# Three stages moved forward by one TensorE stage in the stage order of a two-branch decoder layer

**Trace summary.** How to read it: one execution, slowest core, us unless ns; L and a number is a source line. 1 busy time by engine, 2 the same in 40 slices (tenths; PEclk the granted TensorE clock), 3 DMA queues, 4 the chain that set the end, 5 groups by cost and what they waited for, 6 DMA issues and landing times.

```text
span 1282.8 us, 38863 instructions; the slowest of 8 cores (1263.9 to 1282.8 us)
## 1 busy us (share of the span) xinstructions
PE 1079.9 (84%) x16232; PEld 890.7 (69%) x16232; DVE 918.1 (72%) x1949; ACT 745.8 (58%) x1579; POOL 212.9 (17%) x319
## 2 busy tenths in 40 slices
PE   7795664887772798899999989999999989989965
PEld 7795553666641576688778778778778778868855
DVE  0010324545543689999999999999999999989864
ACT  1000112432232978888697887887877878856542
POOL 0001021445400013112102102102112101111200
PEclk9986676665686899999999999999999999998978
DMA  8999983997463464466576577477577558647564
GB/s 233 199 224 182 118 153 69 135 136 143 133 198 133 163 202 139 133 189 193 176 264 214 158 248 236 151 235 231 158 237 241 159 189 257 185 147 233 150 206 164
DMA packets 134699, 234.50 MB, mean 183 GB/s; under 512 B 42954, under 2 KB 44235, under 8 KB 133964
## 3 DMA queue, kind: packets, MB, share of 16 engines
q1 hardware_dynamic: 130560, 210.48, 54.0%
q0 software_dynamic: 1152, 18.12, 11.1%
q10 hardware_dynamic: 2812, 3.41, 0.9%
HBM read 236.37 MB, written 31.85 MB: 209 GB/s over the span
## 4 chain that ended last, share of the span: by engine, by line
PE 50%; DMA 17%; ACT 13%; DVE 13%; issue 5%; SPq 1%; POOL 1%; DVEq 0%; ACTq 0%; POOLq 0%
PE pv L171 33%; PE pa L171 17%; DMA sb_stg<-wblk 6%; DMA sb_wr<-wblk 3%; DMA sb_wf<-w_ada 3%; DMA sb_HsR<-S 2%; ACT sb_junk L157 1%; ACT sb_NN L157 1%; DMA wblk<-wblk_in 1%; ACT L157 1%; ACT sb_gt L157 1%; ACT sb_sg L157 1%; ACT sb_pv L157 1%; ACT sb_den L157 1%; ACT sb_sqy L157 1%
## 5 line engine op out<-in xcount | busy, mean ns | idle before, releaser
L171 PE MATMUL pv<-sb_hTp,sb_wr 128*128 128x256 bf16 x1984 | 235.8, 274 | 11.1 <-ACT sb_acc L157 3.6
L171 PEld LDWEIGHTS pv<-sb_hTp,sb_wr 128*128 128x128 bf16 x1984 | 189.9, 98 | 41.4 <-DVE sb_xp L136 4.5
L171 PE MATMUL pa<-sb_hTp,sb_wr 128*128 128x256 bf16 x1152 | 139.4, 276 | 5.7 <-ACT sb_Wp L157 1.3
L171 PEld LDWEIGHTS pa<-sb_hTp,sb_wr 128*128 128x128 bf16 x1152 | 109.7, 99 | 25.4 <-ACT sb_NN L157 2.5
L142 DVE SCALAR_TENSOR_TENSOR sb_acc<-sb_QKr,sb_pconv,sb_acc 128x256 f32<-128x256 f32 x192 | 104.6, 610 | 0.0
L171 PE MATMUL pv<-sb_sT,sb_wf 128*128 128x17 f32 x384 | 79.7, 366 | 8.5 <-DMA sb_wf<-w_ada 8.0
L171 PEld LDWEIGHTS pv<-sb_sT,sb_wf 128*128 128x128 f32 x384 | 79.3, 321 | 9.0 <-DMA sb_wf<-w_ada 8.4
L157 ACT ACT_TABLE_LOAD x62 | 79.5, 1283 | 2.5 <-PEq L3271 1.1
L157 ACT ACTIVATE sb_NN<-pa 128x512 bf16<-128x512 f32 (+1 forms) x110 | 58.6, 547 | 3.2 <-PE pa L171 3.2
L136 POOL TENSOR_TENSOR sb_Hm<-sb_Ht,sb_pLt 128x260 f32<-128x260 f32 x32 | 25.3, 790 | 208.2 <-DVE sb_Hp L136 208.2
L171 PE MATMUL pv<-sb_wr,sb_mg 128*128 128x256 bf16 x512 | 58.3, 273 | 1.6 <-DVE sb_mg L136 1.6
(11 more groups left out here) (567 smaller groups left out, 2855.1 us busy)
## 6 DMA issues: line engine op xcount, KB each, us to landing
sb_wr<-wblk SPq DMA_DIRECT2D x272, 512.0 KB, 4.7
wblk<-wblk_in POOLq DMA_DIRECT2D x34, 512.0 KB, 13.4
sb_stg<-wblk SPq DMA_DIRECT2D x34, 512.0 KB, 7.8
sb_wf<-w_ada SPq DMA_DIRECT2D x24, 512.0 KB, 10.1
sb_xh<-xall SPq DMA_DIRECT2D x16, 512.0 KB, 5.6
sb_xp<-xall SPq DMA_DIRECT2D x16, 512.0 KB, 4.6
y<-sb_xp SPq DMA_DIRECT2D x16, 512.0 KB, 3.1
sb_HsR<-S SPq DMA_DIRECT2D x8, 256.0 KB, 7.5
```

The source lines that it names most:

```text
L171: return self.carry(self.h.matmul(out, **kw))
```

**Old kernel.**

- time, median of 3 runs: 1293.9 us (1288.32 to 1355.15)
- profiled execution: 1283.8 us, its span 1282.8 us
- spans of the 8 cores: 1263.9 to 1282.8 us
- PE busy: 1079.9 us (84%)
- VectorE (DVE) busy: 918.1 us (72%)
- ScalarE (ACT) busy: 745.8 us (58%)
- GpSimd (POOL) busy: 212.9 us (17%)

**Computes.**

```python
p = h @ w_in                       # one input projection
p_shift, z_a, qk_pre, v_b, o_b, i_b, f_b, z_b, gl_a, gl_b = split_cols(p, IN_SIZES)
ps = p_shift + mu_shift * (prev - p_shift)          # prev: the row before, token shift
r, k, v, wl, al = split_cols(ps, SHIFT_SIZES)       # wl, al: 64 + 64 columns, the LoRA inputs
w = w0 + jnp.tanh(wl) @ w_decay2                    # data-dependent decay
a = sigmoid(a0 + al @ w_iclr2)
# branch A: RWKV-7 delta-rule state update over r, decay, k, v, kk, a  -> out_a
conv = conv_b + sum(buf[:, j:j + T] * conv_w[j] for j in range(CONV_W))   # 4 taps on q and k
q_b, k_b = jnp.split(silu(conv), 2, axis=-1)
# branch B: chunkwise mLSTM over q_b, k_b, v_b and two gates -> out_b
merged = sigmoid(gl_a) * (out_a @ w_up_a) + sigmoid(gl_b) * (out_b @ w_up_b)
x = x + ada_gate[:, None] * (merged @ w_out)        # then the final RMSNorm
```

**Change tried.** In the list of one section `wl:1` moves ahead of `A:0:1`, `qk:0:1` ahead of `mS:-1:1` and `cm:0:0`, and `qk:0:3` ahead of `L:3:1`. No stage is added, removed or altered; the other lines of the diff are the list wrapped anew. As every engine follows the list, the order changes on each engine that has a part in the two stages that trade places.

```diff
--- before.py
+++ after.py
@@ -1816,16 +1816,17 @@
 
 CHUNKED = ("A", "L", "T", "W", "U", "H", "Y", "T0", "Hb")
 SECTION = """
-mE:-1:1:0 Y:-2 T:-1:6 og:0:0 zb:0:0 zg:0:0 head:1:1 head:1:0 head:1:3 W:-1 A:0:0 T0:0 A:0:4 A:1:0 T0:1 A:1:2 A:0:2 mf:-1:0 A:0:1 wl:1 L:0:1 L:1:1
-mS:-1:1 cm:0:0 qk:0:1 bon:0:1 T:0:2 L:0:2 T:1:2 L:1:2 og:0:1 L:1:3 ct:0:1 m4:-1:0 U:-1 T:1:3 out:-2:0 T:0:3 A:0:3 out:-2:1 mb:-1:0
-H:-1 Hb:-1 m5:-1:0 m6:-1:0 fin:-2 L:0:3 cm:0:1 rkv:1:0:0 A:1:1 T:1:4 md:-1:1 mn:-1:1 Y:-1 T:0:4 sqy:-1:0 L:1:4 mf:-1:1 m4:-1:1 ii:0 ij:0 ik:0 il:0 sqy:-1:1
-L:0:4 var:-1:0 rkv:1:0:1 mu:-1:1 mb:-1:1 T:0:5 W:0 L:1:5 m5:-1:1 m6:-1:1 L:0:5 var:-1:1 zb:0:1 zg:0:1 sg:1:0 qk:0:2 A:2:2 T:1:5 T:0:6 ix:0 A:2:0 T0:2
-pre1:1:0 sc:1:0 post2:-1:0 oA:-1:0 gl:-1:0:0 sq:1:0 za:0:0 post2:-1:1 oA:-1:1 A:1:4 U:0 T:1:6 A:3:0 T0:3 L:2:1 gl:-1:0:1 rkv:1:0:2 kk:1:0 ct:0:2 gl:-1:1:1
-gl:-1:1:0 up:-1:0 mg:-1:0 H:0 Hb:0 A:2:1 ig:0 ih:0 im:0 in:0 id:0 A:1:3 za:0:1 cm:0:2 up:-1:1 mg:-1:1 L:3:1 qk:0:3 ip:0 if2:0 L:3:2 mc:0:0 L:2:2 tk:1:0 T:2:2 W:1 v:0
-L:2:3 mE:0:0:1 Y:0 ct:0:3 T:2:3 L:2:4 U:1 T:3:2 A:2:3 A:3:2 gl:-1:2:1 cm:0:3 pre2:1:0 ep:1:0 pre3:1:0 gl:-1:2:0 mw:0:0 norm:2
-T:2:4 L:2:5 qk:1:0 rkv:1:1:1 rkv:1:1:2 rkv:1:1:0 Y:1 H:1 Hb:1 A:2:4 L:3:3 sq:1:1 bon:1:0 T:3:3 if:1 up:-1:2 mg:-1:2 mE:0:0:0 kk:1:1 L:3:4 W:2
-T:2:5 T:3:4 mk:0:0 sg:1:1 ct:1:0 pre1:1:1 sc:1:1 tk:1:1 gl:-1:3:1 mS:0:0 gl:-1:3:0 head:2:2 T:2:6 ep:1:1 A:3:3 A:3:4 T:3:5 mn:0:0 mu:0:0
-mc:0:1 U:2 mk:0:1 up:-1:3 mg:-1:3 pre2:1:1 L:3:5 A:3:1 H:2 Hb:2 pre3:1:1 md:0:0 mw:0:1 mE:0:1:1
+mE:-1:1:0 Y:-2 T:-1:6 og:0:0 zb:0:0 zg:0:0 head:1:1 head:1:0 head:1:3 W:-1 A:0:0 T0:0 A:0:4 A:1:0 T0:1 A:1:2 A:0:2 mf:-1:0 wl:1 A:0:1 L:0:1
+L:1:1 qk:0:1 mS:-1:1 cm:0:0 bon:0:1 T:0:2 L:0:2 T:1:2 L:1:2 og:0:1 L:1:3 ct:0:1 m4:-1:0 U:-1 T:1:3 out:-2:0 T:0:3 A:0:3 out:-2:1 mb:-1:0
+H:-1 Hb:-1 m5:-1:0 m6:-1:0 fin:-2 L:0:3 cm:0:1 rkv:1:0:0 A:1:1 T:1:4 md:-1:1 mn:-1:1 Y:-1 T:0:4 sqy:-1:0 L:1:4 mf:-1:1 m4:-1:1 ii:0 ij:0
+ik:0 il:0 sqy:-1:1 L:0:4 var:-1:0 rkv:1:0:1 mu:-1:1 mb:-1:1 T:0:5 W:0 L:1:5 m5:-1:1 m6:-1:1 L:0:5 var:-1:1 zb:0:1 zg:0:1 sg:1:0 qk:0:2 A:2:2
+T:1:5 T:0:6 ix:0 A:2:0 T0:2 pre1:1:0 sc:1:0 post2:-1:0 oA:-1:0 gl:-1:0:0 sq:1:0 za:0:0 post2:-1:1 oA:-1:1 A:1:4 U:0 T:1:6 A:3:0 T0:3 L:2:1
+gl:-1:0:1 rkv:1:0:2 kk:1:0 ct:0:2 gl:-1:1:1 gl:-1:1:0 up:-1:0 mg:-1:0 H:0 Hb:0 A:2:1 ig:0 ih:0 im:0 in:0 id:0 A:1:3 za:0:1 cm:0:2 up:-1:1
+mg:-1:1 qk:0:3 L:3:1 ip:0 if2:0 L:3:2 mc:0:0 L:2:2 tk:1:0 T:2:2 W:1 v:0 L:2:3 mE:0:0:1 Y:0 ct:0:3 T:2:3 L:2:4 U:1 T:3:2 A:2:3 A:3:2
+gl:-1:2:1 cm:0:3 pre2:1:0 ep:1:0 pre3:1:0 gl:-1:2:0 mw:0:0 norm:2 T:2:4 L:2:5 qk:1:0 rkv:1:1:1 rkv:1:1:2 rkv:1:1:0 Y:1 H:1 Hb:1 A:2:4 L:3:3
+sq:1:1 bon:1:0 T:3:3 if:1 up:-1:2 mg:-1:2 mE:0:0:0 kk:1:1 L:3:4 W:2 T:2:5 T:3:4 mk:0:0 sg:1:1 ct:1:0 pre1:1:1 sc:1:1 tk:1:1 gl:-1:3:1 mS:0:0
+gl:-1:3:0 head:2:2 T:2:6 ep:1:1 A:3:3 A:3:4 T:3:5 mn:0:0 mu:0:0 mc:0:1 U:2 mk:0:1 up:-1:3 mg:-1:3 pre2:1:1 L:3:5 A:3:1 H:2 Hb:2 pre3:1:1
+md:0:0 mw:0:1 mE:0:1:1
 """.split()
```

**Forecast.** TensorE and VectorE were taken to bound the kernel together, each busy about 94 of 100 us. A net 2.1 us per section, times 8, gave 17 us: 1293.9 + 17 = 1311 us, 8 in 10 between 1295 and 1324.

**After the run.**

| | before | after |
|---|---|---|
| median | 1296.95 us (4 runs) | 1318.93 us (4 runs, 1314.84 to 1320.26) |
| profiled execution | 1283.8 us | 1320.26 us |
| its span | 1282.8 us | 1319.2 us |
| PE, DVE, ACT busy | 1079.9, 918.1, 745.8 us | 1081.7, 913.1, 747.4 us |

A forecast was written before the change was run, and what follows sets the result against it.

The forecast's parts named there:

- Kt behind the tanh: At the first moved q/k projection: ScalarE empties Kt only after the tanh, leaving TensorE idle about 2.1 us.
- The L step behind the q/k projection: At the last q/k projection: the L step is emptied behind 1.5 us of it; its successor starts about 1.2 us later.
- The scores behind the first moved q/k projection: On TensorE the scores stand behind that projection (1.92 us), so VectorE has about 3.2 us without work.
- 2.1 us net per section: Whole section: of 3.3 us on TensorE and 3 to 4 us on VectorE, idle time absorbs some, leaving 2.1 us.
- only waits can change: Whole kernel: no work is added or removed, so the engines' own work stays as it was.
- The way to the other side: VectorE's half of wl comes at once, ScalarE loses nothing, waits of 0.5 us or more per section go: 1288 us.

**Why the prediction found the waits and came out short.**

The kernel became 2.13% slower (1.79 to 2.47%), about 27 us. The main cause is ScalarE's order. Two small emptyings of PSUM now stand behind longer work of ScalarE, and TensorE waits for each: the tile Kt (part 1 of stage A) behind the tanh of the LoRA input projection, and one step of the triangular inverse (stage L) behind the last q/k projection. With the last q/k projection put back the kernel took 1.0104 of the time before; with only that projection moved, 1.0073. Behind the waits the clock falls in places, and a part of the added time is the same matmuls taking longer.

Mean of the eight cores over the last four full sections (from one LoRA stage to the next), worked out from the traces:

| us per section | before | after |
|---|---|---|
| length | 102.5 | 106.5 |
| TensorE idle | 5.6 | 8.3 |
| of it for Kt | 0.5 | 2.4 |
| of it for the L steps | 0.7 | 1.9 |
| of it for ScalarE's scaled starts of a q/k projection | 0.7 | 0.0 |
| TensorE busy | 96.9 | 98.2 |

- **Kt behind the tanh (predicted: 2.1 us of idle TensorE per section).** Right in mechanism and nearly in size. ScalarE waits 1.20 us for VectorE, does the tanh and then Kt, and TensorE stands idle for 1.91 us in front of the next projection. Moving the LoRA stage alone cost 1.0103; giving only ScalarE its old order back, in the fully changed kernel, brought the wait down to 0.19 us and the ratio to 1.0121.
- **The L step behind the q/k projection (predicted: 1.2 us).** Right: 1.15 us of wait in the trace. When ScalarE freed the slot after its copy and emptied the L step next, the wait fell from 1.14 to 0.24 us and the ratio from 1.0073 to 0.9998. The Trainium skill (Perfetto Trace Analysis, section Optimizing Scalar/DVE Operations) says that where ScalarE or VectorE isn't saturated but makes bubbles on another engine, breaking up its instructions may let work finish sooner. This case is close to it: ScalarE is busy 77 of 100 us in the changed kernel, and drawing the three instructions of one stage apart, with none of them cut, took most of the bubble out.
- **The scores behind the first moved q/k projection (predicted: 3.2 us of idle VectorE, counted as "3 to 4 us" and as part of the loss).** The idle time came, 3.34 us with the LoRA stage and this projection moved and 4.58 us with all three, but hardly any of it was on the path. Moving this projection on top of the LoRA stage raised VectorE's wait from 1.36 to 3.34 us, and the time stayed (1295.89 and 1295.58 us, each known to 0.4%). TensorE was equally late in both, and VectorE's later wait for TensorE, before it takes up a gate projection, shrank instead: from 10.6 to 3.7 us in 420 us. So TensorE's lateness set the time there, not VectorE's.
- **The step that failed: 2.1 us net per section.** The prediction added up 3.3 us of waits on TensorE, took 1.2 of them as absorbed because each engine idles 5 to 6 us in 100, and put the matmuls' own time at no change ("only waits can change"). The sum of the waits was right: in a full section those for Kt and for the L steps grew by 3.2 us. But less was absorbed: one later wait, for ScalarE's scaled starts, shrank by 0.7 us, a few others grew, and TensorE's idle time rose by 2.7. The rest of the idle time was no slack. It is short waits, for ScalarE, VectorE and the DMA, each behind a local dependence: the wait for VectorE's Wb is 0.76 us per section before and 0.75 after. And TensorE's busy time for the same matmuls rose by 1.4 us at a lower clock. Together that is 4.1 us per full section and not 2.1.
- **Luck in the number.** From the first LoRA stage to the last, seven sections, the cores took 22.0 us more (635.8 against 613.8), and the rest to the end 3.2 more: 25 us, or 3.1 per section. That this is close to the 3.3 us before the discount is chance: the clock adds to it, and the first sections, which the pipeline is still filling, gain only 0.4, 1.4 and 3.8 us. A further 4.2 us of the profiled executions lie ahead of the first LoRA stage, and no run explains them; its start varies from 407 to 416 us over the runs.
- **The forecast of the verdict.** It held "within 2%" at 0.77 and "slower by over 2%" at 0.21; the interval of 1.79 to 2.47% takes in both. 1318.9 us lies inside the range of 1295 to 1324, near its upper end.
- **What the prediction left out: the clock.** Behind the longer wait the granted clock falls from 1.00 to 0.50 for some microseconds, and the projection takes 2.96 us instead of 1.92; the mean clock of the steady part went from 0.995 to 0.980. The Trainium skill (TensorE: Matmul & The Clock Gate, section What's actually happening) has the gate go to half rate after TensorE has been idle; this trace agrees in that the fall comes right behind the stretch with PE busy 0.54 of 2 us. Over the seven sections TensorE's busy time rose by 5.8 us and its idle time by 16.2. How much of the 5.8 us the kernel would win back at a steady clock is open. With TensorE's wait filled with unused matmuls that projection took 1.92 us again, but the clock then fell elsewhere in the section, its mean stayed at 0.982, and the ratio of 1.0194 (1.016 to 1.0229) can't be told from that of the change. That the two parts measured alone add up to 1.0177 doesn't bound it either, as with the last q/k projection moved alone TensorE is already busy for 4.3 us more. The waits cost by themselves all the same: with the LoRA stage alone moved, the seven sections took 8.0 us more and TensorE's busy time did not rise.
- **The way to the other side** (VectorE's backlog shrinks, so that ScalarE loses nothing) did not come: in every run with the changed order of ScalarE, VectorE reached its half of the LoRA projection 1.2 us (median) after ScalarE was ready.

**What to carry to other kernels.**

When one list orders every engine, moving a stage forward on TensorE also moves it forward on the engine that empties PSUM. Ask first what that engine does inside the stage, above all whether it waits there for a third engine, and which ring slot is freed behind it: here a wait of 1.2 us inside a stage became 1.9 us of idle TensorE, once per section. And subtract from such a wait only later waits on the path that can be named and would shrink by it (here one of 0.7 us, with 5.6 us of idle TensorE in the section), not the idle time that the profile shows elsewhere. Then ask what the wait does to the clock of the matmuls behind it. An evacuation in several instructions can be split: free the slot after the copy, empty what TensorE waits for, and do the rest from the copy.

**What the runs showed of the hardware.**

In the changed kernel TensorE is busy over 90 of 100 us, and still the granted clock dropped to its lower level for a while behind waits for Kt of about 1.9 us: behind 28 of 40 such waits (eight cores) it went from 1.00 to a mean below 0.95 over the next 2 us. It did not follow each such wait: with the LoRA stage and the first q/k projection moved, it fell so behind 14 of 40, and in one section the projection behind the same wait of 1.91 us ran at full speed (1.92 us). With the LoRA stage alone moved, where the wait is 1.58 us and the scores come ahead of it, it fell behind none of 40. And filling one wait only let the clock fall at another place.
